# A four-layer diffusion backbone on 8 cores: order of the first loads and projections, and the order of the biased-score buffers

**Profile.** The page is one execution under the profiler, slowest core; times in us unless marked ns, Lnnn a source line. Parts: engine busy times, 40 slices in busy tenths (PEclk is TensorE's granted clock), DMA queues, the critical chain, the costliest instruction groups (busy, mean ns, idle before and its releaser), DMA issues.

```text
span 2127.1 us, 36990 instructions; the slowest of 8 cores (2105.6 to 2127.1 us)
## 1 busy us (share of the span) xinstructions
PE 1953.1 (92%) x13308; PEld 977.9 (46%) x13308; DVE 982.9 (46%) x1509; ACT 1112.4 (52%) x1612; POOL 316.2 (15%) x423
## 2 busy tenths in 40 slices
PE   1879999999998878999998999999999896899999
PEld 0334666444443344444443466644444344544444
DVE  0756455743133367643137845564312336664311
ACT  1757889532026677532027789954302676754300
POOL 1433111000014300000004511100000440000000
PEclk9897889999999967999999999999999997699999
DMA  9576545366436762266444675535743766324451
GB/s 170 137 129 155 118 92 101 60 118 121 78 67 136 161 195 100 60 119 120 79 70 118 157 157 106 106 66 93 129 77 67 135 160 199 115 41 79 73 113 53
DMA packets 62474, 235.40 MB, mean 111 GB/s; under 512 B 18144, under 2 KB 18272, under 8 KB 39776
## 3 DMA queue, kind: packets, MB, share of 16 engines
q0 software_dynamic: 34160, 155.29, 42.1%
q1 hardware_dynamic: 28144, 77.75, 10.4%
HBM read 350.55 MB, written 37.75 MB: 183 GB/s over the span
## 4 chain that ended last, share of the span: by engine, by line
PE 77%; ACT 8%; DVE 5%; DMA 4%; issue 4%; POOL 1%; DVEq 0%; ACTq 0%; SPq 0%; POOLq 0%
PE ps L912 21%; PE ps L898 21%; PE ps L702 9%; PE ps L765 6%; ACT work L997 5%; PE ps L886 5%; PE ps L709 4%; PE ps L852 3%; PE ps L747 3%; DMA nv<-vst 2%; DMA xT_sb<-xT 2%; PE ps L671 1%; PE ps L720 1%; ACT hT L956 1%; ACT work L1019 1%
## 5 line engine op out<-in xcount | busy, mean ns | idle before, releaser
L898 PE MATMUL ps<-hT,slab 128*128 128x512 bf16 x2048 | 446.5, 379 | 2.8 <-ACT hT L956 2.8
L912 PE MATMUL ps<-work,slab 128*128 128x512 bf16 x2048 | 443.2, 379 | 0.0
L997 ACT ACTIVATE work<-ps 128x1024 bf16<-128x1024 f32 x320 | 310.6, 1024 | 30.5 <-PE ps L747 28.9
L912 PEld LDWEIGHTS ps<-work,slab 128*128 128x128 bf16 x2048 | 200.4, 98 | 241.6
L898 PEld LDWEIGHTS ps<-hT,slab 128*128 128x128 bf16 x2048 | 199.3, 98 | 242.7 <-issue 4.6
L702 PE MATMUL ps<-hT,slab 128*128 128x512 bf16 x1024 | 260.4, 395 | 28.6 <-ACT hT L956 27.9
L765 PE MATMUL ps<-work 128*128 128x129 bf16 x2560 | 213.8, 229 | 1.5 <-DVE rsn_osb L1150 0.6
L765 PEld LDWEIGHTS ps<-work 128*128 128x128 bf16 x2560 | 155.2, 101 | 78.9 <-issue 71.9
L1229 DVE SCALAR_TENSOR_TENSOR xT_sb<-ps,modT,xT_sb 128x512 f32<-128x512 f32 x64 | 48.0, 750 | 304.0 <-PE ps L912 304.0
L702 PEld LDWEIGHTS ps<-hT,slab 128*128 128x128 bf16 x1024 | 102.8, 100 | 164.9 <-issue 57.8
L945 ACT ACTIVATE sqs<-xT_sb 128x512 bf16<-128x512 f32 x70 | 44.1, 630 | 256.7 <-DVE xT_sb L1229 225.9
(11 more groups left out here) (132 smaller groups left out, 2198.2 us busy)
## 6 DMA issues: line engine op xcount, KB each, us to landing
slab<-w_fc POOLq DMA_DIRECT2D x64, 1024.0 KB, 8.6
slab<-w_ada POOLq DMA_DIRECT2D x48, 1024.0 KB, 9.1
slab<-w_qk POOLq DMA_DIRECT2D x16, 1024.0 KB, 10.6
nk<-work SPq DMA_DIRECT2D x64, 256.0 KB, 2.5
nv<-vst SPq DMA_DIRECT2D x64, 256.0 KB, 2.8
tabs<-bias SPq DMA_DIRECT2D x16, 1024.0 KB, 6.1
hT<-bias SPq DMA_DIRECT2D x16, 1024.0 KB, 5.1
slab<-w_v POOLq DMA_DIRECT2D x8, 1024.0 KB, 8.8
```

The costliest lines, as they stand in the source:

```text
L898: ins = e.matmul(bank(n % 4), slab(it)[:, kc * 512 + (f % 4) * 128:kc * 512 + (f % 4) * 128 + 128], h3[:, kc, half(hf)], start=kc == 0, st ...
L912: ins = e.matmul(bank(g % 4), slab(it)[:, kc * 128:(kc + 1) * 128], h1T[:, kc, half(hf)], start=kc == 0, stop=kc == 31)
L997: e.activation(out=PT[n % 160 % 6], in_=ps[:, 1024 * (n % 2):1024 * (n % 2) + 1024], func=AF.Exp, scale=0.125)._wait_ge(sd_mm, n + 1).then ...
```

**Old kernel.**

| what | value |
|---|---|
| time, median of 3 runs | 2120.63 us (lowest 2118.8) |
| the profiled execution: time, span | 2128.62 us, 2127.1 us |
| TensorE matmul busy | 1953.1 us (92%) |
| ScalarE busy | 1112.4 us (52%) |
| VectorE busy | 982.9 us (46%) |
| GpSimd busy | 316.2 us (15%) |
| chain that ended last: PE, ACT, DVE, DMA, issue | 77%, 8%, 5%, 4%, 4% |

**Reference program.**

```python
def modulation(cond, w_ada_l, b_ada_l):
    m = (jax.nn.silu(cond) @ w_ada_l + b_ada_l)[:, None, :]
    return jnp.split(m, 6, axis=-1)
...
    for l in range(DEPTH):
        mp = modulation(c_ctx[None, :], w_ada[l], b_ada[l])
        ms = modulation(c, w_ada[l], b_ada[l])
        hp = rms_norm(yp, norm_mix_g[l]) * (1 + mp[1]) + mp[0]
        hs = rms_norm(ys, norm_mix_g[l]) * (1 + ms[1]) + ms[0]
        if l % N_MIXERS == 0:
            qp, kp, vp = diff_qkv(hp, w_qkv_diff[i], q_norm_diff_g[i], k_norm_diff_g[i])
            ...
        else:
            qs, kls, vls = na_qkv(hs, w_qkv_na[i], q_norm_na_g[i], k_norm_na_g[i])
            os_ = na_latent_attend(qs, kls, vls, cache_na_k[:, i], cache_na_v[:, i], rel_bias_na[i])
            # per window: softmax(q k * scale + bias, q k_ctx * scale) v
            ...
        yp = mlp_residual(yp, mp[3], mp[4], mp[5], norm_mlp_g[l], w_fc1[l], w_fc2[l])
        ys = mlp_residual(ys, ms[3], ms[4], ms[5], norm_mlp_g[l], w_fc1[l], w_fc2[l])
```

**Patch.** Four things change. The second modulation slab, and with it all later ones in GpSimd's queue, is issued when x's first half has landed; x's second half is issued after the first column group's slab and not after the second's. In layer 0 the projections of two column groups, and not of three, go over the first half before the second half begins, with four v tiles in a row behind them, and the second half's norm stands earlier in the list. `xs2` becomes the second biased-score buffer and `vst2` the fourth; the waits go with them.

```diff
-    nv = [2, 2, 2, 2, 2, 2, 0, 4] if l else [0, 2, 2, 2, 2, 4, 0, 4]
+    nv = [2, 2, 2, 2, 2, 2, 0, 4] if l else [0, 4, 2, 2, 2, 2, 0, 4]
...
     if l == 0:
-        blocks = blocks[0:6:2] + blocks[1:6:2] + blocks[6:]
+        blocks[1], blocks[2] = blocks[2], blocks[1]
...
-                if here and (n >= 1 or len(here) > 3):
+                if l == 0 and b == 1:
+                    if n == 3:
+                        groups += [[v] for v in here]
+                elif here and (n >= 1 or len(here) > 3):
                     groups.append([here.pop(0)])
...
-    extra = {7: [("nsa", l, 0, c, 1) for c in range(8)]}
-    extra[11] = [("nsq", l, 0, 1, c) for c in range(8)] + [("nrs", l, 0, 1), ("ntw", l, 0, 0, 1)]
+    extra = {5: [("nsa", l, 0, c, 1) for c in range(8)]}
+    extra[7] = [("nsq", l, 0, 1, c) for c in range(8)] + [("nrs", l, 0, 1), ("ntw", l, 0, 0, 1)]
     for c in range(8):
-        here = extra.setdefault(12 + c // 2, [])
+        here = extra.setdefault(8 + c // 2, [])
         here += ([("ntw", l, 0, c + 1, 1)] if c < 7 else []) + [("nap", l, 0, c, 1)]
-    extra[18] = [("ones", l)]
+    extra[12] = [("ones", l)]
...
-        sbias = [b.rearrange("p (h n) -> p h n", h=2) for b in (rsn_osb[:, 0:1024], vst2[:, :], rs2[:, :], xs2[:, :])]
+        sbias = [b.rearrange("p (h n) -> p h n", h=2) for b in (rsn_osb[:, 0:1024], xs2[:, :], rs2[:, :], vst2[:, :])]
...
                     if n == 0:
-                        e.wait_ge(slab_ld[slab_buf["qk", 0, 1]], 16 * slab_load["qk", 0, 1])
+                        e.wait_ge(slab_ld[slab_buf["qk", 0, 0]], 16 * slab_load["qk", 0, 0])
                         e.dma_start(out=xT[:, :, half(1)], in_=x_d[:, :, half(1)]).then_inc(x_ld[1], 16)
...
                 if kind == "ld":
                     slab_free(it[1:])
+                    if n == 1:
+                        e.wait_ge(x_ld[0], 16)
...
                     if t % 48 == 1:
+                        e.wait_ge(q_bo, 32 * (l + 1))
+                    if t % 48 == 2:
+                        e.wait_ge(q_fin, 32 * (l + 1))
+                    if t % 48 == 3:
                         e.wait_ge(v_bf, 16 * (l + 1))
+                        e.wait_ge(v_ex, 16 * (l // 2 + 1))
                         e.wait_ge(v_st[0], 16 * 8 * (l + 1))
                         e.wait_ge(v_st[1], 16 * 8 * (l + 1))
-                        e.wait_ge(v_ex, 16 * (l // 2 + 1))
-                    if t % 48 == 3:
-                        e.wait_ge(q_bo, 32 * (l + 1))
```

**Outcome.** Run time went down by 0.98%.

The changed kernel takes 2100.31 us (lowest 2095.39) beside 2119.72 us of the kernel before: a ratio of 0.9902, 95% interval 0.9879 to 0.9925, or 20.8 us less (15.9 to 25.6). The profiled execution took 2100.39 us with a span of 2098.9 us, on core 5. TensorE is busy 1932.2 us (92%). The mean granted TensorE clock of the eight cores is 0.952 in its profile and 0.945 in that of the kernel before. The medians are of all runs, while the ratios, and the gains worked out from them, leave out runs in which one die or both ran at a lower clock.

What follows compares the result with a forecast made beforehand. TensorE is busy 92% of the span, so only holes around it can be won back: 4 + 3 + 4 + 10 = 21 us, less about 7, leaves 14 us: 2107 us, from 2094 to 2121.

Steps and rivals of the forecast that it cites:

- The start of layer 0: TensorE's idle time from 45 to 61 us, 5.9 us: 4 us won as x's first half comes early.
- The second half of x: Layer 0, TensorE's 6.8 us idle from 90 to 111 us: 3 us won, with squares and normalisation earlier.
- the thinner cover: Layer 0: four projection groups fewer cover the wait for x's second half; part of about 7 us given back.
- the strongest way to slower: Layer 0: x's second half no earlier, four groups fewer cover it, first column group later; about 13 us lost, 2133 us.
- The slabs' reuse: Layer 0, 8.5 us of TensorE idle from 131 to 161 us: alternating halves frees slabs singly, 4 us won.
- The granted clock: TensorE's clock, expected lower where the engine idles less; part of about 7 us given back.
- the 7 us of give-back: Deduction of about 7 us from the 21 us sum, for a lower granted clock and the thinner cover.
- Neighbourhood attention: Second biased add's 20.7 us wait in two layers for v's last stores: half won, 10 us, three adds going ahead.

**Why the forecast of a small gain was right, and what made it.**

The kernel became faster by 20.8 us of 2119.72 (ratio 0.9902), where 14 us were forecast. The gain has two causes of about equal size. One is the order of layer 0's list of projections, v tiles and norm: with all of layer 0's changes alone the kernel took 8.9 us less, with the old order beside the other changes only 7.8 us less, and those 7.8 us are what the new order of the biased-score buffers, the other cause, gives by itself (8.0 us). The waits of the loads, from which the change has its first name, gave nothing. These partial times were taken on one chip, apart from the pair of 20.8 us, so two sets of traces are told apart below; numbers of traces are medians of the eight cores where no core is named.

**The start of layer 0 was wrong.** The prediction took 4 us from the idle time of 45 to 61 us, as x's first half would come early. It came 23 us earlier (21.7 us, after 44.6), but the first projection began at 56.5 us and not at 54.7. The modulation slabs and the first column group's slab come one behind the other, some 8 us each; holding them back until x has landed moves them all back, the first column group's from 50.6 to 56.3 us. The prediction named this bound and still took a gain. With the wait of the slabs taken out of the changed kernel, x's first half landed at 44.2 us again and the kernel took 22.6 us less than before, as much as with the wait; in the traces attention then began 2.9 us earlier than with it. So the wait costs some 3 us in the traces; in the times the two cannot be told apart, as they were not taken side by side.

**The second half of x was right in mechanism, and won no idle time.** x's second half was issued 2 us earlier and landed 5 us later (82.6 us, after 77.4), behind the delayed slabs. GpSimd's squares ended 1.2 us later. The normalisation, which shared its stretch with four v tiles alone, then took 12.1 us from the last square to the last normalised tile, after 19.0, and the second half was ready 5.4 us earlier, where 3 us were taken. But four projection groups fewer covered the squares, and TensorE's wait for them grew from 4.8 to 10.7 us. From the first projection to the normalised second half TensorE idled 12.8 us, after 12.2: the thinner cover, which the prediction feared, ate what the normalisation won. The 13 us of loss that it named as the strongest way to slower did not come, since the work behind this stretch got shorter.

**The slabs' reuse was right.** Four groups of projections, 2.16 us apart, that stood ahead of the second half now stand behind it, some 8.6 us of work. Still it takes 77.3 us from the normalised second half to the first exponential of attention, where it took 78.9. Column groups are done with one after another, so slabs are freed and loaded from 117 us on and not from 126; the second v slab is there at 128.0 us, after 141.9, and TensorE no longer waits 5.5 us for it (on the profiled core). TensorE idled 3.9 us in this stretch, after 9.1, so 5.2 us were won where 4 were taken. Part came back as another wait: stores of k, 11 to 15 us long beside those loads, now stand in the chain, where a store of v of 22.1 us stood.

**The granted clock gave, where the prediction let it take.** Part of the 7 us of give-back was for a lower clock where TensorE idles less. Over the same stretch, from the normalised second half to the first exponential, the granted clock was 1.00 (the 2.4 GHz level), after 0.93, and a projection matmul took 379 ns, after 399. Ahead of it, where TensorE now waits longer for the squares, the clock was lower (0.82 after 0.90). In all, the same work from the first projection to the first exponential took 9.7 us less (125.2 us, after 134.9): 4.7 us of idle time and 5.0 us of busy time. With the projections 1.8 us later, attention begins 8.0 us earlier. The other set shows the same: with layer 0's changes alone this work took 123.2 us, of which TensorE idled 15.9, and with the buffers alone 133.9 and 21.1; with the old order the clock behind the normalised half was 0.94 again.

**Neighbourhood attention was right, and about the size forecast when alone.** The forecast was half of the 20.7 us that the second biased add waits in two layers, 10 us; the buffers alone gave 8.0 us (5.1 to 11.0). The wait itself stays: the add that writes v's staging still waits for the last store of v, 18.5 us in the two layers after 20.7 (one core each). But three adds and not one stand ahead of it, so their exponentials and products are done in the wait. TensorE's own wait changed its name: before it waited 9.1 us for the slot of the blocked add, after it waits up to 6.8 us for a normalisation that stands behind the blocked add in VectorE's order. These are TensorE's waits of the kernel before from 733 to 765 us and of the changed kernel from 714 to 748 us:

```profile
PE ps L812 <- DVE vst L1193: 9.1, 1, 9.1
```

```profile
PE ps L874 <- DVE tw L1216: 8.4, 3, 6.8
```

In the traces of the whole change the two neighbourhood layers are 5.7 and 6.3 us shorter than before, and with the buffers alone 6.4 and 5.3 us shorter than with layer 0's changes alone. Both pairs say some 12 us in all, just above the interval of the 8.0 us that the time gives (5.1 to 11.0). The stores of v land no sooner after the change: the last of them took 12.5 and 11.6 us from issue to landing before and 13.0 and 12.1 us after the change.

**The sum was met in part by luck.** 4 + 3 + 4 + 10 = 21 us were added up and 7 us taken off. Without that deduction the forecast would have met the measured 20.8 us, but with 4 us at the start that do not exist, 3 us that the thinner cover ate, and without the 5.0 us of the clock.

**What stays open:** the two parts alone add up to 16.9 us and the whole gave 20.8; the intervals overlap, and the whole change was not timed beside the parts. Without the slabs' wait it was, with 22.6 us less, so the wait may cost some of the difference.

**What to carry to other kernels.**

Where a queue of weight loads bounds the start, sending one input ahead may only move the wait to the last load, as it did here: add up the bytes that must be there before the first real work, since their order matters only for what can be done in between. A gain was to be had in the order of consumption: finish with a buffer early and its next load can fall into a stretch in which the transfers are idle. Count what the engine does with the time as well: about half of what the new order won here was a higher granted clock. When a rotating set of buffers takes in one that is late to come free, put that one last; the wait is then covered by the work of the others, though an engine that works in order still stops all that stands behind it.

**What the runs showed of the hardware.**

Small transfers from SyncE's queue crawl while GpSimd's queue is full of slabs: a 256 KB store of v took 13.8 us (median 2.8 us) with 85.9% of the engines' time on GpSimd's queue, and x's first half, 2 MB, took 44.2 us beside the slabs and 20.2 us with one slab beside it. That the slabs did it is shown by taking out the slabs' wait alone, with which x landed at 44.2 us again and not at 20.9. The Trainium skill ("DMA: Bandwidth & Descriptors", section "Queues, rings and completion order") says that each DMA engine goes round between the queues that have work, a packet at a time. The trace agrees that both queues move at once. By packets they are nearer to each other than by time: 232 packets of GpSimd's queue and 160 of SyncE's moved in that stretch, but by the shares a packet of the first took about seven times as long. How the engines choose between the queues, no run here shows.

TensorE's granted clock differed in a stretch in which the engine had hardly a pause in either kernel: from 111 to 131 us it was busy 18.4 to 20.0 of 20 us on every core, and the clock was 0.83 to 0.95 before and 1.00 on all eight cores after the change. In the 21 us ahead of it TensorE had idled 6.1 us before and 2.1 us after (medians of the cores).
